# Attention probabilities scaled in the turning product, by a scaled identity from GpSimd

**Trace summary.** How to read it: one execution, slowest core, us unless ns; L and a number is a source line. 1 busy time by engine, 2 the same in 40 slices (tenths; PEclk the granted TensorE clock), 3 DMA queues, 4 the chain that set the end, 5 groups by cost and what they waited for, 6 DMA issues and landing times.

```text
span 3320.2 us, 38337 instructions
## 1 busy us (share of the span) xinstructions
PE 3101.6 (93%) x14344; PEld 2342.1 (71%) x14344; DVE 1854.3 (56%) x2617; ACT 1178.1 (35%) x1671; POOL 7.0 (0%) x15
## 2 busy tenths in 40 slices
PE   8999998999897999688999999997999999999998
PEld 1234547888646898566898955676888888888886
DVE  0010536455425775442786056427888888887887
ACT  1011321000222101232101033226777777777776
POOL 0000000000000000000000000000000000000000
PEclk9999899999997999779999755797999999999999
DMA  9832012222211544112443200124998998988986
GB/s 379 291 133 76 13 51 89 89 101 89 88 63 39 206 177 152 51 39 102 140 177 139 102 13 1 51 102 182 350 359 332 351 349 335 371 335 326 375 334 235
DMA packets 82664, 596.56 MB, mean 180 GB/s; under 512 B 9040, under 2 KB 10064, under 8 KB 11024
## 3 DMA queue, kind: packets, MB, share of 16 engines
q1 hardware_dynamic: 80960, 583.04, 47.0%
q0 software_dynamic: 1616, 12.30, 0.9%
HBM read 594.26 MB, written 1.05 MB: 179 GB/s over the span
## 4 chain that ended last, share of the span: by engine, by line
PE 89%; DVE 6%; ACT 2%; issue 2%; DMA 1%; ACTq 0%; DVEq 0%; SPq 0%; POOLq 0%
PE bank L433 14%; PE bank L603 7%; PE bank L607 7%; PE bank L606 7%; PE bank L1307 6%; PE bank L1311 6%; PE bank L1310 6%; PE bank L938 5%; PE bank L447 4%; PE bank L742 3%; PE bank L729 3%; PE bank L1340 3%; PE bank L1343 3%; PE bank L1344 3%; PE bank L735 2%
## 5 line engine op out<-in xcount | busy, mean ns | idle before, releaser
L573 DVE TENSOR_TENSOR ring_part<-ring,arena_part 128x2048 fp32r<-128x2048 f32 x437 | 984.2, 2287 | 58.9 <-ACT arena_part L1554 54.5
L1554 ACT ACTIVATE arena_part<-ring 128x2048 fp32r<-128x2048 f32 x339 | 642.9, 1918 | 156.4 <-DMA ring<-in_stream 156.1
L603 PE MATMUL bank<-arena_part 128*128 128x256 f32 (+1 forms) x1584 | 509.7, 322 | 31.1 <-issue 24.4
L607 PE MATMUL bank<-arena_part,ring_part 128*128 128x256 f32 (+1 forms) x1584 | 506.0, 319 | 0.0
L1307 PE MATMUL bank<-arena_part 128*128 128x512 f32 x896 | 355.1, 396 | 3.2 <-issue 2.7
L1311 PE MATMUL bank<-arena_part 128*128 128x512 f32 x896 | 350.0, 391 | 0.0
L1310 PE MATMUL bank<-ring_part,arena_part 128*128 128x512 f32 x896 | 349.2, 390 | 0.0
L603 PEld LDWEIGHTS bank<-arena_part 128*128 128x128 f32 x1584 | 303.2, 191 | 59.8 <-issue 26.0
L606 PE MATMUL bank<-h_part,arena_part 128*128 128x256 f32 (+1 forms) x1056 | 338.2, 320 | 0.0
L433 PE MATMUL bank<-h_normed,ring 128*128 128x256 f32 (+1 forms) x1024 | 309.5, 465 | 24.7 <-issue 11.6
L607 PEld LDWEIGHTS bank<-arena_part,ring_part 128*128 128x128 f32 x1584 | 303.6, 192 | 20.8
(11 more groups left out here) (246 smaller groups left out, 3921.3 us busy)
## 6 DMA issues: line engine op xcount, KB each, us to landing
ring<-in_stream SPq DMA_DIRECT2D x555, 1024.0 KB, 4.8
consts<-in_small POOLq DMA_DIRECT2D x1, 3051.0 KB, 14.5
arena<-in_ab_bias POOLq DMA_DIRECT2D x1, 2048.0 KB, 35.0
arena<-in_t_bias POOLq DMA_DIRECT2D x1, 2048.0 KB, 10.0
x_stream<-in_x_t POOLq DMA_DIRECT2D x1, 1024.0 KB, 21.7
x_stream<-in_ctx_t POOLq DMA_DIRECT2D x1, 1024.0 KB, 28.5
x_stream<-in_mem_t POOLq DMA_DIRECT2D x1, 1024.0 KB, 6.0
arena<-in_band_bias POOLq DMA_DIRECT2D x1, 1024.0 KB, 12.2
```

Of the source, the lines that this page charges most:

```text
L573: return nc.vector.tensor_tensor(low, value, high.bitcast(F32), ALU.subtract)
L603: m = nc.tensor.matmul(out_ap, w_high, high, start=start, stop=False)
L607: return nc.tensor.matmul(out_ap, w_low, high, start=False, stop=stop)
L1554: nc.scalar.activation(high, ring[:, where], ACT.Copy).then_inc(sem("moe_high"), 1)
```

**Old kernel.**

| | before |
|---|---|
| median of 3 runs | 3321.72 us (3318.14 to 3323.1) |
| profiled execution, its own time | 3322.03 us |
| its span | 3320.2 us |
| TensorE matmuls busy | 3101.6 us, 93% |
| VectorE busy | 1854.3 us, 56% |
| ScalarE busy | 1178.1 us, 35% |
| GpSimd busy | 7.0 us |
| first attention | about 350 to 434 us |
| latent and banded attention | about 1400 to 1468 us |
| three-branch attention | about 1915 to 2115 us |
| cross attentions | about 1590 and 2207 to 2219 us |
| chain that ended last: TensorE, VectorE, ScalarE | 89%, 6%, 2% |

**Computes.**

```python
m = jnp.maximum(jnp.max(logits, -1, keepdims=True), s)
e = jnp.exp(logits - m)
p = e / (jnp.sum(e, -1, keepdims=True) + jnp.exp(s - m))
...
o = jnp.einsum('bkgqs,bskd->bqkgd', p.astype(v.dtype), vb)
...
gt = jax.nn.sigmoid(gate_logits).reshape(B, S, H, 3)
return gt[..., 0:1] * o_cmp + gt[..., 1:2] * o_slc + gt[..., 2:3] * o_win
```

**Modification.** The exponentials are no longer scaled on VectorE. GpSimd, which did nothing in the attention stages, multiplies the 128 x 128 identity by the per-row factor (the inverted sum, times the gate) into one of three buffers, and the T step becomes a plain matmul of the unscaled exponentials with this scaled identity as the moving operand, in place of a transpose with the constant identity. The sum's inversion and the gate stay on VectorE and signal GpSimd; GpSimd signals TensorE. Before it overwrites a buffer, GpSimd waits until the T bank of three jobs earlier has been read. GpSimd keeps account of the banks by marks that TensorE's program leaves.

```diff
--- before.py
+++ after.py
@@ -161,6 +161,7 @@
         score_buf = [area(AT + 516 * i, 516) for i in range(3)]
         exp_buf = [area(AT + 1548 + 516 * i, 516) for i in range(3)]
         pt_buf = [area(AT + 3096 + 512 * i, 512) for i in range(2)]
+        diag_buf = [area(AT - 384 + P * i, P) for i in range(3)]
         sqv = area(0, DC * TT, "p (c t) -> p c t", c=DC)
         ada_rows = area(4096, 24 * P)
 
@@ -732,7 +733,7 @@
                     e = exp_buf[a % 3]
                     for t in range(0, nk, P):
                         n = min(P, nk - t)
-                        m = nc.tensor.transpose(PS[b][0:n, t:t + P], e[:, t:t + n], ident)
+                        m = nc.tensor.matmul(PS[b][0:n, t:t + P], e[:, t:t + n], diag_buf[a % 3], start=True, stop=True)
                 else:
                     book.eng.wait_ge(*book.freed(turn_of["T", a]))
                     o, n_v = j["out"], len(j["v"])
@@ -774,13 +775,13 @@
                 j = jobs[a]
                 r = stats[:, 8 + a % 4:9 + a % 4]
                 book.eng.wait_ge(sem("exp_ready"), book.up("exp_ready"))
-                nc.vector.reciprocal(r, stats[:, 4 + a % 4:5 + a % 4]).then_inc(sem("dve_step"), 1)
-                book.eng.wait_ge(sem("dve_step"), book.up("dve_step"))
-                if j["gate"] is not None:
-                    nc.vector.tensor_tensor(r, r, j["gate"], ALU.mult).then_inc(sem("dve_step"), 1)
+                if j["gate"] is None:
+                    nc.vector.reciprocal(r, stats[:, 4 + a % 4:5 + a % 4]).then_inc(sem("sum_inverted"), 1)
+                else:
+                    nc.vector.reciprocal(r, stats[:, 4 + a % 4:5 + a % 4]).then_inc(sem("dve_step"), 1)
                     book.eng.wait_ge(sem("dve_step"), book.up("dve_step"))
-                e = exp_buf[a % 3][:, 0:j["nk"]]
-                nc.vector.tensor_scalar(e, e, r, None, ALU.mult).then_inc(sem("probs_ready"), 1)
+                    nc.vector.tensor_tensor(r, r, j["gate"], ALU.mult).then_inc(sem("sum_inverted"), 1)
+                book.eng.wait_ge(sem("sum_inverted"), book.up("sum_inverted"))
 
             last_v = None
             for what, a in order(len(jobs)):
@@ -824,6 +825,18 @@
                 if what == "V":
                     last_v = book.turn - 1
 
+        def attention_pool(book, jobs):
+            turn_of = {}
+            for what, a in order(len(jobs)):
+                book.turn += 1
+                turn_of[what, a] = book.turn - 1
+                if what == "S":
+                    book.eng.wait_ge(sem("sum_inverted"), book.up("sum_inverted"))
+                    if a >= 3:
+                        book.eng.wait_ge(*book.freed(turn_of["T", a - 3]))
+                    nc.gpsimd.tensor_scalar(diag_buf[a % 3], ident, stats[:, 8 + a % 4:9 + a % 4], None, ALU.mult)\
+                        .then_inc(sem("probs_ready"), 1)
+
         def job(q, k, nk, scale, v, out, p0=0, bias=None, mask=None, sink=None, gate=None, add=False):
             return dict(q=q, k=k, nk=nk, scale=scale, v=v, out=out, p0=p0, bias=bias, mask=mask, sink=sink,
                         gate=gate, add=add)
@@ -981,6 +994,7 @@
                 m.then_inc(full(b), 1)
             for taken in bk.all_freed(bk.turn - 16, 12):
                 pe.wait_ge(*taken)
+            marks["ab"] = bk.turn
             attention_pe(bk, ab_jobs())
             pe.wait_ge(sem("sgu_ready"), bk.up("sgu_ready", 4))
             out_products(h_all, 2)
@@ -1162,6 +1176,7 @@
             for taken in bk.all_freed(bk.turn - 24, 8):
                 pe.wait_ge(*taken)
             pe.wait_ge(sem("bias_landed"), 48)
+            marks["dsa"] = bk.turn
             attention_pe(bk, dsa_jobs())
             uv = small_at("w_uv", "p (h n) -> p h n", h=8)
             for taken in bk.all_freed(bk.turn - BANKS, BANKS):
@@ -1171,6 +1186,7 @@
                 pe.wait_ge(free(b), bk.emptied())
                 nc.tensor.matmul(PS[b][half(h % 2), X2], uv[:, h, :], o_lat[:, h, :], start=True, stop=True)\
                     .then_inc(full(b), 1)
+            marks["band"] = bk.turn
             attention_pe(bk, band_jobs())
             out_products(h_x, 1)
 
@@ -1188,6 +1204,7 @@
                 token_products(bk, w, lambda k, t: xv[:, k, SEQ + t * P:SEQ + (t + 1) * P], 2)
                 for taken in bk.all_freed(bk.turn - 10, 10):
                     pe.wait_ge(*taken)
+                marks["cross", n] = bk.turn
                 attention_pe(bk, cross_jobs())
                 out_products(h_x, 1, 4)
                 ln(last_products)
@@ -1230,6 +1247,7 @@
             m.then_inc(full(b), 1)
             for taken in bk.all_freed(bk.turn - 8, 8):
                 pe.wait_ge(*taken)
+            marks["nsa"] = bk.turn
             attention_pe(bk, nsa_jobs())
             out_products(h_x, 1)
             ln(last_products)
@@ -2060,6 +2078,8 @@
             pool.dma_start(area(T5, 4096), ab_bias).then_inc(sem("ab_landed"), 16)
             pool.dma_start(area(T5 + 4096, 1024), sgu).then_inc(sem("ab_landed"), 16)
 
+            bk.turn = marks["ab"]
+            attention_pool(bk, ab_jobs())
             bk.turn = marks["cd_done"] + 8
             for taken in bk.all_freed(marks["cd_done"], 8):
                 pool.wait_ge(*taken)
@@ -2072,6 +2092,10 @@
                 nc.gpsimd.affine_select(out=idx_score[:, t, :], in_=idx_score[:, t, :], compare_op=ALU.is_ge,
                                         fill=NEG, base=t * P, pattern=[[-1, SEQ]], channel_multiplier=1)\
                     .then_inc(sem("score_masked"), 1)
+            for name, jobs in (("dsa", dsa_jobs()), ("band", band_jobs()), (("cross", 0), cross_jobs()),
+                               ("nsa", nsa_jobs()), (("cross", 3), cross_jobs())):
+                bk.turn = marks[name]
+                attention_pool(bk, jobs)
 
 
         @block.sync
```

**Effect.** Change in run time: +1.7%.

The changed kernel took 3376.66 us (median of 4 runs, 3374.12 to 3379.94) against 3319.93 us (3318.03 to 3323.1) for the kernel before beside it: 56.7 us more, ratio 1.017, 95% interval 1.0153 to 1.0188. The profiled executions took 3374.12 us (span 3372.3) and 3322.03 us (span 3320.2).

The account below looks back on a forecast made before the run. The prediction took TensorE's own stream as the bound: +51 us of matmul cost less about 10 us of filled waits gave +40 us at an unchanged clock. Allowing for a clock rise, the likeliest time was 3358 us, range 3288 to 3378 us.

Parts of the forecast that it names:

- sum for an unchanged clock: Whole kernel: dearer turns add 51 us, less about 10 us of waits filled, so +40 us.
- TensorE's own stream bounds the attention stages: Last attention stage: TensorE busy 108.07 of 110 us, waits for VectorE's scaling only 5.1 us in 200, so freeing VectorE gains little.
- A float32 matmul costs 0.21 us more than a transpose: TensorE's turns: 0.21 us more per 128-column chunk at low clock, 0.11 at high; last stage's 128 chunks +27 us.
- The longer matmuls fill some 10 us of waits: TensorE's waits: the added matmul time fills about 10 us of them, taken off the +51 us.
- The lead of two jobs hides the pass and the hop to GpSimd: Attention jobs: GpSimd's pass of 128 columns and one more hop between engines have two jobs' lead to hide in.
- The clock may rise in the three-branch stage: Last attention stage: clock rises from 0.50, saving 30 to 50 us, total near 3290 us; chance of over 0.2% faster 0.35.
- The first stage: First attention: 96 chunks, mostly at clock 1.00, +12 us.
- The latent, banded and cross stages: Two middle attentions: 48 chunks, mostly low clock, +8 us; two cross attentions: 32 chunks at high clock, +4 us.

**Why the prediction was right in its direction, and where its sum was off.**

The prediction had 3358 us as the likeliest time, 36 us above the 3321.72 us that it knew, in a range of 3288 to 3378 us; its sum for an unchanged clock was 40 us, and the likeliest time lay a little lower for the chance that the clock rises. The kernel took 3376.66 us, 56.7 us more than the kernel before. The main cause is TensorE's: with the plain matmul put in place of the transpose, and nothing else changed, the kernel took 3360.55 us, 39.1 us more than before. The rest, 16 to 18 us by the medians, came with the scaling's move to GpSimd.

- **TensorE's own stream bounds the attention stages, so relief of VectorE is worth next to nothing: right for the three-branch stage, too wide for the others.** VectorE lost 53.8 us of work, and every stage became longer. In the three-branch stage before, TensorE was busy 193.0 of 198.3 us and held 85% of the chain that ended last, VectorE 12%. In the latent and banded stages it was busy only 60.1 of 94.2 us and waited 31.8 us for VectorE's scaling, 22.8 us of that once, at the start.
- **A float32 matmul costs 0.21 us more than a transpose for each 128-column chunk at the low clock: right in kind, too low.** In the trace each chunk went from one instruction to two. With the matmul alone the turning steps of a round of six jobs with 8 chunks grew by 2.1 us, 0.27 us a chunk or 34 us over the 16 rounds of the three-branch stage, where 27 us were forecast. A wait of 0.23 us in each round went by it, so the round grew from 12.35 to 14.26 us and the stage from 198.3 to 229.0 us, by 30.7 us. The forecast had taken the product with the values as its measure, which steps on after 1.05 us; the two-chunk turning step takes 1.14 us. The Trainium skill (TensorE: Matmul & The Clock Gate, Terms) credits trn2's transpose mode with being "4× faster for FP32"; here the step with two chunks went from 0.62 us to 1.14 us, a factor of 1.8, so the measurement decides.
- **The longer matmuls fill some 10 us of waits: near.** The matmul alone lowered TensorE's waits for the scaling from 50.6 to 43.3 us, by 7.3 us.
- **The lead of two jobs hides the pass and the hop to GpSimd: this step failed.** The sum had them at nothing, and they cost 13 to 23 us. The cleanest comparison changes only the engine that makes the scaled identity: with the scaled identity made by VectorE the kernel took 3354.08 us, 22.6 us less than with GpSimd, and TensorE's waits for it were 41.9 instead of 60.7 us. With the transposes kept, VectorE's scaling left out and GpSimd's pass and its signals in place, the attention stages took 13.0 us more than before. The pass on GpSimd took 602 ns; VectorE's scaling took 286 ns for 128 columns and 353 ns for 256. VectorE itself was not slowed by GpSimd's work: its bias pass on 256 columns took 424 ns before and after. From the start of the pass that adds the next job's bias to the turning step that the scaling released, the path was 1972.72 to 1974.40 = 1.68 us before and 2011.79 to 2013.78 = 1.99 us after. In every round of six jobs TensorE stood 0.40 us at the turn behind the shortest scores (15 keys): 17 waits with 8.5 us in the three-branch stage, where there had been 17 with 5.1 us and the matmul alone left one of 1.4 us. A round with GpSimd lasts 14.64 us and with the matmul alone 14.26 us, so 0.38 us is the hop's price there. The lead covers most jobs of that stage, not those in which two wide jobs on VectorE meet a short step on TensorE.
- **The size of GpSimd's pass was not in the sum at all.** The trace before had one hint: GpSimd's two masks of 256 columns, 0.81 us together. A pass of 128 columns came out longer than each of those (602 against 438 ns in the trace after), so this size could not be scaled down by columns from that row. The Trainium skill (GPSIMD Engine Reference, 3.1) explains the cost of its instructions by software dispatch and a join of eight cores on top of the elements; the trace agrees that its pass is longer, 602 against 286 ns of VectorE for 128 columns, without showing which of them makes it.
- **The clock may rise in the three-branch stage and bring the kernel near 3290 us: did not happen.** The granted clock stayed at 0.50, which is 1.2 GHz, over the whole stage in the changed kernel, with the matmul alone and with the identity made by VectorE. The Trainium skill (TensorE: Matmul & The Clock Gate, Part 4) says that a transpose does not count as work towards the full clock as a matmul does; by that rule the change could only help the clock, yet here the stage stayed at the low level with a matmul in every step.
- **The first stage: 12 us were forecast, 6.7 us came, and the clock makes the difference.** The stretch from 360 to 375 us was at 0.89 instead of 0.50. That is no steady gift: in the profiled execution with the matmul alone that clock was still 0.50 at 380 us, and the stage took 98.9 us instead of 86.4; with the identity made by VectorE it rose early and the stage took 89.6 us. Since the execution with the matmul alone took 3368.47 us and the median of its kernel is 3360.55, such a shift may be worth about 8 us between runs of one kernel. The mean granted clock of whole runs fits this: 0.917 in that execution and 0.921 in the other three of its kernel; in the changed kernel 0.920 in the two runs near 3374 us, and 0.918 and 0.917 in those of 3378.85 and 3379.94 us. Where in those runs the clock was lower is not shown, as one execution of each kernel was profiled, nor is it shown what sets the moment of the rise.
- **The latent, banded and cross stages** were forecast at 8 and 4 us and cost 6.1 and 2.3 us. With the matmul alone the latent and banded ones cost 2.9 us (94.2 to 97.1 us), with GpSimd's pass and the transposes kept 3.7 us (97.9 us), so there the hop was worth more than the matmul: it lengthened TensorE's waits from 31.8 to 36.5 us. The first and longest of them grew only from 22.8 to 23.2 us; the others came job by job.

So the direction was right, and so was the mechanism of the matmul. The total came 19 us above the likeliest time, and 17 us above the sum, because the hop to GpSimd was taken as hidden, at nothing, and cost 13 to 23 us. That the sum for the matmul (40 us) met the 39.1 us measured is in part luck: it had 7 us too little for the turning steps of the three-branch stage, but 5 us too much for the latent and banded stages and 4 us too much for the cross attentions, which with the matmul alone took 29.3 us together, against 29.7 us before. It is luck too that the range held: its upper end lies 1.3 us above the median, and two of the four runs lie beyond it.

What is left open: which part of the 602 ns of GpSimd's pass is fixed and which goes by columns was not tried, nor what would bring the three-branch stage to the high clock. The cost of the hop stays between 13 and 23 us, as it depends on the kernel that it is measured against and on the moment at which the clock rises in the first stage. The kernel with the identity made by VectorE is also 6.5 us below the one with the matmul alone; outside the first stage their attention stages differ by only 1.6 us in the profiled executions, and how much of the rest is the clock is not shown.

**What to carry to other kernels.**

Before work is folded into a transpose, price the transpose as what it becomes: a float32 matmul of the same chunk cost TensorE 0.27 us more at 1.2 GHz here (0.24 us after the waits that it filled) and 0.13 us at 2.4 GHz, 304 times in all, mostly where TensorE set the pace, to free an engine that did not. A lead of two jobs is no proof that a hop is hidden: compare the path from one engine's result to the next engine's use with the shortest stretch of work between them in a round, as in the three-branch stage the wait appeared only there, once a round. When a change has two parts, run each alone; here they added up to the tenth of a microsecond in the largest stage, and not in the first one, where the clock rose at another moment in each profiled execution.

**What the runs showed of the hardware.**

- GpSimd took 602 ns to multiply a 128 x 128 float32 tile by a per-row factor and 438 ns for a masked select on 128 x 256; VectorE took 286 ns for the product on 128 x 128. On GpSimd the pass with fewer columns was the longer one.
- At the low clock TensorE moved on from two 128-column float32 transposes after 0.62 us and from two plain matmuls of the same shape after 1.14 us; at the high clock four of each took 0.58 and 1.09 us.
- The granted clock stayed at 0.50 for 235.7 us in which TensorE's matmuls were busy 227.2 us by the trace. This stretch of small products looked full in the busy time and still ran at 1.2 GHz.
